# A transformer step with routed experts: the first tile's token rows in SBUF instead of PSUM

**Profile.** The page is one execution under the profiler, slowest core; times in us unless marked ns, Lnnn a source line. Parts: engine busy times, 40 slices in busy tenths (PEclk is TensorE's granted clock), DMA queues, the critical chain, the costliest instruction groups (busy, mean ns, idle before and its releaser), DMA issues. The chain is left out here.

```text
span 4879.1 us, 50291 instructions
## 1 busy us (share of the span) xinstructions
PE 4306.5 (88%) x17506; PEld 2768.5 (57%) x17506; DVE 3358.2 (69%) x6895; ACT 911.5 (19%) x2261; POOL 2007.6 (41%) x1842
## 2 busy tenths in 40 slices
PE   8989969869877999999979898898689689999998
PEld 3368847434445665666644786564334556666665
DVE  6947665886878697666630676658687777866666
ACT  2112252212441000000010223421125400000000
POOL 0013340654643565544410233326466255554554
PEclk9999969989998999999999998799899899999999
DMA  8700011896888999999941000139698799999999
GB/s 304 243 18 2 1 54 61 310 377 220 322 298 316 408 408 406 404 408 408 407 164 40 6 1 20 35 138 348 267 342 329 271 365 408 408 401 408 408 407 354
DMA packets 390578, 1279.98 MB, mean 262 GB/s; under 512 B 39724, under 2 KB 79780, under 8 KB 387510
## 3 DMA queue, kind: packets, MB, share of 16 engines
q0 software_dynamic: 221184, 805.40, 43.1%
q1 hardware_dynamic: 169144, 471.36, 25.6%
HBM read 1235.01 MB, written 38.99 MB: 261 GB/s over the span
## 5 line engine op out<-in xcount | busy, mean ns | idle before, releaser
L1881 POOL DMA_INDIRECT z<-in_peer_v,experts x768 | 858.5, 1118 | 734.1 <-DVE w L2327 413.6
L1881 POOL DMA_INDIRECT z<-in_peer_u,experts x768 | 812.4, 1058 | 810.3 <-DVE state L2306 474.8
L2225 PE MATMUL ps<-hT,z 128*128 128x256 f32 x4096 | 925.8, 379 | 0.5 <-ACT o L2004 0.5
L2225 PEld LDWEIGHTS ps<-hT,z 128*128 128x128 f32 x4096 | 779.5, 190 | 212.8 <-issue 120.4
L2327 DVE SCALAR_TENSOR_TENSOR w<-z,state,w 128x1024 f32<-128x1024 f32 x508 | 651.4, 1282 | 278.8 <-DMA z<-in_peer_v,experts 252.9
L2306 DVE CUSTOM_DVE_ANT_0 z<-z,o 128x1024 f32<-128x1024 f32 x512 | 624.2, 1223 | 317.1 <-DMA z<-in_peer_u,experts 293.8
L2235 PE MATMUL ps<-w 128*128 128x512 f32 x1360 | 637.7, 613 | 74.6 <-DVE w L2360 64.8
L2246 PE MATMUL ps<-z,o 128*128 128x512 f32 x1024 | 473.2, 613 | 41.6 <-DMA z<-in_peer_v,experts 36.1
L2235 PEld LDWEIGHTS ps<-w 128*128 128x128 f32 x1360 | 260.8, 196 | 361.2 <-issue 269.1
L2015 ACT ACTIVATE w<-ps 128x256 f32<-128x256 f32 x256 | 97.9, 383 | 1726.2 <-PE ps L2225 1570.9
L2235 PE MATMUL ps<-z,w 128*128 128x512 f32 x688 | 324.3, 616 | 47.9 <-DVE w L2360 43.7
(11 more groups left out here) (455 smaller groups left out, 5831.1 us busy)
## 6 DMA issues: line engine op xcount, KB each, us to landing
z<-in_peer_ut SPq DMA_DIRECT2D x256, 512.0 KB
w<-in_peer_v SPq DMA_DIRECT2D x170, 512.0 KB
z<-in_peer_v SPq DMA_DIRECT2D x86, 512.0 KB
gate<-in_w_mod SPq DMA_DIRECT2D x80, 512.0 KB, 4.5
w<-in_w_in SPq DMA_DIRECT2D x10, 2048.0 KB, 10.3
dense_gates<-z SPq DMA_DIRECT2D x8, 2048.0 KB
dense_gates<-w SPq DMA_DIRECT2D x8, 2048.0 KB
w<-dense_gates SPq DMA_DIRECT2D x16, 1024.0 KB
```

Source lines behind the costliest of these rows:

```text
L1881: eng.indirect_dma_start(slot, None, at_layer_rows(table), bass.IndirectOffsetOnAxis(ap=m.experts[:, i % 2, k:k + 1], axis=0)).then_inc(lo ...
L2225: mm = eng.matmul(to[:, 0:NT], m.table_u[b % TABLE_U][:, c, :], m.hT[:, c, D0:TOK], start=(c == 0), stop=(c == KC - 1))
```

**Starting point.**

- time, median of 3 (lowest to highest): 4744.47 us (4742.32 to 4747.49)
- span of the profiled execution: 4879.1 us
- PE busy: 4306.5 us (88%)
- DVE busy: 3358.2 us (69%)
- POOL busy: 2007.6 us (41%)
- ACT busy: 911.5 us (19%)
- dots of the first tile (source ps), both layers: 256, 304.1 us, mean 1209 ns
- dots of the other fetched tiles (source o), both layers: 512, 624.2 us, mean 1223 ns
- gathers, both layers: 1536 issues on POOL

**Task.**

```python
def block(x):                       # x: 128 tokens x 1024
    q = (x @ p['peer_wq']).reshape(PEER_BLOCK, PEER_HEADS, 2, PEER_HALF)
    s1 = jnp.einsum('nhd,hkd->nhk', q[:, :, 0], p['peer_k1']).astype(jnp.float32)
    s2 = jnp.einsum('nhd,hkd->nhk', q[:, :, 1], p['peer_k2']).astype(jnp.float32)
    ...                             # top 16 of each, top 16 of the sums
    g = jax.nn.softmax(best, axis=-1).astype(x.dtype)
    act = jax.nn.gelu(jnp.einsum('nhkd,nd->nhk', U[idx], x))
    return jnp.einsum('nhk,nhkd->nd', g * act, V[idx])
```

**Change tried.** Once TensorE has turned the token rows, ScalarE copies them (two copies of 128 x 512) from PSUM into what was ring slot 13. The 128 dots of the first tile wait for that copy and read it. The ring has 12 slots for the first 180 requests of a layer, then 8 as before. The first dense sum, which writes PSUM banks 0 and 1 again, waits for the copy and not for the dots.

```diff
-RING, DIAGS = 13, 8
-LATE_RING, EARLY_ROWS = 8, 182
+RING, DIAGS = 12, 8
+LATE_RING, EARLY_ROWS = 8, 180
...
                 keep_first(0)
                 keep_first(1)
+                eng.wait_ge(first_turned, 1)
+                for b in range(2):
+                    ins = eng.activation(m.first_rows[:, b * 512:(b + 1) * 512], m.ps[:, b, :], ACT.Copy)
+                ins.then_inc(first_rows_kept, 1)
...
                     if b == 0:
-                        eng.wait_ge(used_v, SLOTS)
+                        eng.wait_ge(first_rows_kept, 1)
...
-                h_first_rows = m.ps[:, 0:2, :].rearrange("p b n -> p (b n)")
...
                         if i == 0:
-                            eng.wait_ge(first_turned, 1)
+                            eng.wait_ge(first_rows_kept, 1)
...
-                    eng.tensor_tensor_reduce(row_j, row_j, h_first_rows if i == 0 else m.h_row, 1.0, 0.0, ALU.mult, ALU.add,
+                    eng.tensor_tensor_reduce(row_j, row_j, m.first_rows if i == 0 else m.h_row, 1.0, 0.0, ALU.mult, ALU.add,
...
+    m.first_rows = zall[:, RING * D:(RING + 1) * D]
```

More of the change, by code:

```diff
@@ L1732, in stage_experts @@
         route_steps = sem("route_steps")
-        first_turned, diags_ready = sem("first_h_turned"), sem("weight_diagonals_ready")
+        first_turned, first_rows_kept, diags_ready = sem("first_h_turned"), sem("first_rows_kept"), sem("weight_diagonals_ready")
         gelu_ready, weights_ready = sem("gelu_ready"), sem("weights_ready")
```

**Outcome.** New time over old: 1.0123, so slower.

The changed kernel took 4804.28 us (median of 4, 4792.0 to 4805.58), the kernel before 4745.89 us (4742.32 to 4747.49) beside it: ratio 1.0123, 95% interval 1.0107 to 1.0138, or 58 us more.

What follows compares the result with a forecast made beforehand. It took TensorE's 39.02 us stall behind a weight load as the bound: stall 30 us shorter, dots 20 us later, row sum about 15 us earlier per layer, 30 less a few: minus 22, so 4722 us, range 4680 to 4772.

Steps and rivals of the forecast that it cites:

- That a gather is held while the dot runs: GpSimd in the expert stage: a gather issued during an SBUF dot waits for its end, 1.82 us against 0.94 us.
- That the dots end 10 to 25 us later per layer: First tile's 128 VectorE dots: slower gather issue makes them end 10 to 25 us later per layer.
- the worst pace, a row per 2.28 us: GpSimd gets in at every second dot, one row per 2.28 us, until VectorE runs out of rows.
- That this delay had slack: After the dots: VectorE waits 40.35 us for ScalarE, behind TensorE's chain stalled 39.02 us, so later dots fit.
- the 8 us that it gave back in the rest of the kernel: DMA-bound remainder: a few us of the 30 us gain over two layers are lost again, leaving minus 22 us.
- That thinner gathers would speed up the weight load: Weight load during the dots: thinner gathers leave it DMA time, and TensorE's stall shrinks by 30 us.
- The counter-case named, later dots that push back a weight load: Gathers stay dense until the ring is full; weight load 15 us later per layer, 4775 us; slower by over 0.2%: 0.24.
- That the copies and the lost slot are nearly free: Two ScalarE copies of 0.60 us each run while it idles; one slot fewer moves one gather, about 1.3 us.
- Costing the SBUF dot itself: VectorE's dot alone: 1.22 us over SBUF against 1.20 us over PSUM, so the new source by itself saves nothing.

**Why the prediction was wrong.**

The change copied the first tile's token rows from PSUM to SBUF and let 128 dot products per layer read them there; the prediction was 4722 us, slightly faster, and the kernel took 4804.28 us against 4745.89.

**The main cause.** A VectorE dot whose two inputs both lie in SBUF holds back the row gather that GpSimd issues meanwhile until the dot ends, and the time lost so was on the critical path. In the changed kernel the gathers of the second layer's dot phase took 1315 ns in the mean instead of 967 (measured with the same kernel and only the dots back on PSUM). GpSimd became the one that sets the pace: the 27.5 us that it had waited for free slots there are gone, VectorE waited 24.6 us for rows instead of 11.8, and the last of the 128 dots began 226 us after the first instead of 201 to 203. TensorE's weighted sum of the tile's V rows (the row sum) waits for that last dot, so it began 23.4 us later in the first layer and a further 25.2 us later in the second. With only the operand moved to an SBUF tile (the tile's rows before normalisation), 13 ring slots and no copy, the kernel took 4795.02 us (ratio 1.0106, 1.0089 to 1.0123). With the copies, their wait and the ring of 12 slots kept and the operand back in PSUM, and so the first dense sum waiting for the dots again, it took 4748.71 us (1.0011, 1.0000 to 1.0022).

**That a gather is held while the dot runs: right.** The prediction read it from one gather of 1.82 us. In the changed kernel a gather of 1.98 us began 1.09 us before the dot beside it ended, and the 115 gathers that began within a dot in the second layer ended 0.91 us behind that dot, with a standard deviation of 0.11 us. Each gather reads its row numbers from an SBUF tile (`experts`). The Trainium skill states it under "SBUF — State Buffer", "Who interferes with whom": a VectorE instruction with two SBUF inputs contends with a GpSimd instruction that reads SBUF, and one with at most one such input, outside its 2-port perf modes, does not. This trace agrees: 0.94 us beside PSUM dots, up to 1.99 us beside SBUF dots. The same section of the Trainium skill infers that VectorE's `tensor_tensor` leaves descriptor generation alone. Here the indirect gathers were held, also beside a TENSOR_TENSOR (1.65 us, rows in the last section), and for them the measurement decides; whether it is their read of the row numbers or another access that is held, no run separates.

**That the dots end 10 to 25 us later per layer: right, at the upper end.** From dot 0 to dot 127 the changed kernel took 226.6 and 225.9 us in its two layers, the kernel before 202.7 and 201.4: 24 us each. The pace behind it was milder than the one forecast. From the 33rd to the 64th request of a layer the gathers began 1.7 us apart in the mean instead of 1.3; the worst pace, a row per 2.28 us, shows only in short stretches (gathers begun at 3384.27 and 3386.55), since VectorE soon ran out of rows and its dots were then no longer 1.14 us apart.

**That this delay had slack: the step that failed.** The prediction took TensorE's standstill of 39.02 us behind a weight load, and VectorE's wait of 40.35 us behind it, for properties of the kernel. They belonged to the one profiled execution, which spanned 4879.1 us where the timed ones took 4742 to 4749; none of the four other profiles, of this kernel, the changed one and the two variants, shows the standstill. Profiled again at 4744.1 us, the same kernel has no idle time before those score matmuls (line 2087) and 11.5 us before their weight loads, over both layers together, where the longer profile has 80.6 us before the matmuls. Its row sum begins 3.5 us after the last dot has ended. There was nothing to win back, and 24 us per layer passed through in full: the row sum began 23.4 us later in the first layer (1094.97 against 1071.55) and 48.6 us later in the second (3449.61 against 3400.98), and the profiled spans differ by 46.0 us. The sum needed no other term: 2 x 24 us late dots, no stall to shorten, about 4793 us. Even with the slack granted, the prediction's sum does not follow from its terms: dots 20 us later against a wait of 40.35 us give a row sum 20 us earlier, not 15, and no row stands behind the 8 us that it gave back in the rest of the kernel.

The spans shown are 46 us apart and the medians 58. The profiled run of the changed kernel was the fastest of its four (4792.0 us; the others 4804 to 4806). Where those further 12 us lie no trace shows.

**That thinner gathers would speed up the weight load: nothing to gain.** The score matmuls behind that load waited 0.0 us in the changed kernel's profile and in the 4744.1 us profile of the kernel before, so an earlier load could give nothing.

**The counter-case named, later dots that push back a weight load: right in direction, wrong in mechanism.** The load, issued at 3363.17, held nothing up; TensorE was done with the scores and the turned rows at 3429 and waited 20.64 us for the dots' successors. Its price of 15 us per layer was too low, since the whole delay counts and not what is left after a stall.

**That the copies and the lost slot are nearly free: right.** Together they cost 4 us, with an interval that reaches from 0 to 10 us.

**Costing the SBUF dot itself: right and small.** 1.239 us against 1.220 in the mean, 9.4 us over both layers. Some 5 us of it are in six dots of 1.81 to 2.27 us, which GpSimd held in its turn (the last section has rows).

**What to carry to other kernels.**

Where VectorE runs beside gathers that GpSimd issues, look at the place of VectorE's second operand. In this kernel it decided whether GpSimd could keep up: an operand in PSUM left the gathers at 0.94 us, one in SBUF made them up to 1.99 us, and a source that looks equally fast in its own row (1.20 us in PSUM, 1.22 us in SBUF) cost 1.1 to 1.2% of the kernel. Before a stall in a profile is counted as slack, compare the profile's span with the timed runs: one that is 2.8% longer may contain the very wait that the argument rests on. Then ask what waits for the end of the slowed phase; here that was a row sum with 3.5 us between it and the last dot.

**What was unexpected of the hardware.**

- Gathers and dots fall into step. Late in the phase, with dots 1.28 us apart, the gathers of the changed kernel last 0.96 to 0.99 us and begin about 0.1 us before a dot ends, so the hold costs almost nothing there. In the first half of the dots, where ranking steps of VectorE stand between them, the phase lost 18 to 19 us per layer. From the changed kernel's timeline, VectorE and GpSimd:

```profile
3427.03 1.23 DVE L2309 CUSTOM_DVE_ANT_0 z<-z 128x1024 f32<-128x1024 f32 x1
3428.18 0.08 DVE L2309 DVE_READ_ACCUMULATOR2_ANT state<- 128x1 f32 x1
3428.30 1.23 DVE L2309 CUSTOM_DVE_ANT_0 z<-z 128x1024 f32<-128x1024 f32 x1
...
3426.81 0.97 POOL L1881 DMA_INDIRECT z<-in_peer_u,experts  x1 [0.30 <-issue]
3428.09 0.98 POOL L1881 DMA_INDIRECT z<-in_peer_u,experts  x1 [0.30 <-issue]
```

- Only a dot that already ran when the gather began held it: the gather begun at 3428.09 waits for the dot that ends at 3428.18 and is not disturbed by the next one, which begins at 3428.30 while it still runs. Of the gathers that began between dots and had a dot begin while they ran, the 27 of both layers took 0.93 to 1.07 us.

- The hold also works the other way. GpSimd's TENSOR_TENSOR of line 1850 reads two inputs from SBUF. An SBUF dot that began while it ran, at 3246.78, took 2.27 us; six dots of the changed kernel are stretched so, to 1.81 us and more. No PSUM dot beside the same instruction took over 1.22 us. First the changed kernel, then the kernel before (second profile):

```profile
3246.67 1.27 POOL L1850 TENSOR_TENSOR x<-x,w 128x512 f32<-128x512 f32 x1
3246.78 2.27 DVE L2309 CUSTOM_DVE_ANT_0 z<-z 128x1024 f32<-128x1024 f32 x1 [0.93 <-DMA z<-in_peer_u,experts]
...
3200.19 1.28 POOL L1850 TENSOR_TENSOR x<-x,w 128x512 f32<-128x512 f32 x1
3201.15 1.22 DVE L2306 CUSTOM_DVE_ANT_0 z<-z,ps 128x1024 f32<-128x1024 f32 x1 [0.44 <-DMA z<-in_peer_u,experts]
```

- The kernel before has the hold too, in its ranking steps. A gather that began within VectorE's TENSOR_TENSOR of line 1601, whose inputs lie in SBUF, took 1.65 us and ended 0.92 us after VectorE's next instruction began (second profile):

```profile
3336.20 1.25 DVE L1601 TENSOR_TENSOR o<-o,const 128x1024 f32<-128x1024 f32 x1
3336.61 1.65 POOL L1881 DMA_INDIRECT z<-in_peer_u,experts  x1 [0.30 <-DVE state L2306]
3337.34 1.24 DVE L2306 CUSTOM_DVE_ANT_0 z<-z,ps 128x1024 f32<-128x1024 f32 x1
```
